# Split float32r products for the mixer's weights in a hybrid decoder layer

## The diff under test

The products of the branch, output and query weights of tiles 0 to 2 are made of three float32r products each: high row by high weight, high row by low weight, low row by high weight. Tile 3 keeps float32 products. The weights come in 24 pieces of 128x1024 per tile in place of 12 of 128x2048, through a ring of 6 slots (8 for tile 3). For each piece of tiles 0 to 2 ScalarE casts a high part into a ring of four, and GpSimd subtracts it from the piece in place. The turned rows of the outputs and of the mixed sum are cast by ScalarE and their low parts made by VectorE; the query products use the high and low parts of the expert layer's input that were made already. Key arrays, which held each key twice with zeros in the other half of the partitions, are held once, and their memsets are gone. The space that this frees holds two of the four high pieces, and two of the four blocks of u are loaded only after the last split product.

```diff
-    m.akT = sb("akT", [P, 2, 4, KEYS])
-    m.bkT = sb("bkT", [P, 2, KEYS])
-    m.ikT = sb("ikT", [P, 2, KEYS])
+    m.akT = sb("akT", [P, 4, KEYS])
...
+    m.bkT = sb("bkT", [P, KEYS])
+    m.ikT = sb("ikT", [P, KEYS])
...
-                    nc.gpsimd.memset(m.akT[:], 0.0)
-                    nc.gpsimd.memset(m.bkT[:], 0.0)
...
-W_PIECES = 12
-W_SLOTS = 4
+W_PIECES = 24
+FROM_BRANCH_B, FROM_BRANCH_A, FROM_OUT, FROM_QUERY = 0, 4, 8, 16
+SPLIT_TILES = NT - 1
+SPLIT_PIECES = SPLIT_TILES * W_PIECES
+W_RING, W_LAST_RING, HIGH_PIECES = 6, 8, 4
...
+    def splits_behind(step):
+
+        if step == UNITS:
+            return list(range(HIGH_PIECES))
+        return [p + HIGH_PIECES for p in products_in(step) if p + HIGH_PIECES < SPLIT_PIECES]
...
             def load(n):
...
+                if n == 2:
+                    sp.wait_ge(s["pieced"], SPLIT_PIECES)
...
+            def split_products(out, pieces, xh, xl, high_ready={}, low_ready={}):
+
+                def by_low(p, c):
+                    if c in low_ready:
+                        pe.wait_ge(*low_ready[c])
+                    for k in range(2):
+                        last = nc.tensor.matmul(out, xl[:, c + k], wh_ring[p % HIGH_PIECES][:, k],
+                                                start=False, stop=(p == pieces[-1][0] and k == 1))
+                    last.then_inc(s["pieced"], 1)
+
+                for n, (p, c) in enumerate(pieces):
+                    pe.wait_ge(s["w_low"], p + 1)
+                    if c in high_ready:
+                        pe.wait_ge(*high_ready[c])
+                    for k in range(2):
+                        nc.tensor.matmul(out, xh[:, c + k], wh_ring[p % HIGH_PIECES][:, k], start=(n == 0 and k == 0), stop=False)
+                        nc.tensor.matmul(out, xh[:, c + k], wl_ring[W_SLOT[p]][:, k], start=False, stop=False)
+                    if n == 1:
+                        by_low(*pieces[0])
+                    if n >= 1:
+                        by_low(p, c)
...
+            def out_product(t, half):
+
+                pieces = [(W_PIECES * t + FROM_OUT + 4 * half + q, 2 * q) for q in range(4)]
+                if t < SPLIT_TILES:
+                    pe.wait_ge(s["rowT_split"], 4 * t + 3)
+                    split_products(bank(m, SIDE + half), pieces, rowT_high, rowT_low,
+                                   {4: (s["mixedT_ready"], 2 * t + 2)}, {4: (s["rowT_split"], 4 * t + 4)})
+                else:
+                    pe.wait_ge(s["mixedT_ready"], 2 * t + 2)
+                    products(bank(m, SIDE + half), pieces, mixedT)
...
+            def high_of_piece(p):
+
+                act.wait_ge(w_loaded[W_SLOT[p]], 16 * W_USES[p])
+                if p >= HIGH_PIECES:
+                    act.wait_ge(s["pieced"], p - HIGH_PIECES + 1)
+                nc.scalar.copy(wh_ring[p % HIGH_PIECES][:], w_ring[W_SLOT[p]][:]).then_inc(s["w_high"], 1)
...
+                for p in splits_behind(step):
+                    high_of_piece(p)
                 if step == len(ALL_UNITS) + 1:
-                    for n in range(UH_COLS):
+                    for n in range(2):
                         u_high(n)
+                if step == len(ALL_UNITS) + 2:
+                    u_high(2)
...
+            for p in range(SPLIT_PIECES):
+                pool.wait_ge(s["w_high"], p + 1)
+                nc.gpsimd.tensor_tensor(wl_ring[W_SLOT[p]][:], w_ring[W_SLOT[p]][:], wh_ring[p % HIGH_PIECES][:].bitcast(F32),
+                                        ALU.subtract).then_inc(s["w_low"], 1)
...
+            def low_of_row(sem, count):
+
+                for k in range(2):
+                    dve.wait_ge(sem, count + k + 1)
+                    high, low = (x[:, 4 * k:4 * k + 4].rearrange("p c t -> p (c t)") for x in (rowT_high, rowT_low))
+                    nc.vector.tensor_tensor(low, bank(m, SIDE + k), high.bitcast(F32), ALU.subtract
+                                            ).then_inc(s["rowT_split"], 1)
...
                             high, low = split[:, 0, :, PLACE[t]], split[:, 1, :, PLACE[t]]
-                            link(nc.vector.tensor_copy(high, headT[:]))
+                            nc.vector.tensor_copy(high, headT[:]).then_inc(s["x_high"], 1)
+                            dve.wait_ge(s["x_high"], t + 1)
```

More of the change, by code:

```diff
@@ L505, in index_sums @@
             def index_sums():
-                for k, (i, lo, hi, _) in enumerate(INDEX_GROUPS):
+                for k, (i, lo, hi, per_bank) in enumerate(INDEX_GROUPS):
                     out = first_score[i]
@@ L510, in index_sums @@
                     for h in range(lo, hi):
-                        relu = relus_of(k)[:, h - lo]
+                        at, b = divmod(h - lo, 2)
+                        relu = relus_of(k)[:, b * per_bank + at]
                         if h == 0:
@@ L638, in turn_out @@
                 key_lo = columns_of(i)
-                halves = [slice(0, HEAD), slice(HEAD, P)]
                 if kind == "small":
[L641 to L644, removed]
+                    nc.scalar.copy(m.bkT[:, key_lo:key_lo + r], ps[:, 0])
+                    nc.scalar.copy(m.ikT[:, key_lo:key_lo + r], ps[:, 1]).then_inc(turned_out, 1)
                 elif kind == "ak":
-                    for k, half in enumerate(halves):
-                        last = nc.scalar.copy(m.akT[half, k, :, key_lo:key_lo + r], ps[half])
-                    last.then_inc(turned_out, 1)
+                    nc.scalar.copy(m.akT[:, :, key_lo:key_lo + r], ps).then_inc(turned_out, 1)
                 else:
@@ L778, in _ @@
                         for h in range(lo, hi):
-                            b, at = divmod(h - lo, per_bank)
+                            at, b = divmod(h - lo, 2)
+                            rows = slice(b * HEAD, (b + 1) * HEAD)
                             last = nc.tensor.matmul(index_scores(k)[:, b, at * w:(at + 1) * w],
-                                                    m.iqT[:, h // 2, tile * P:(tile + 1) * P], m.ikT[:, h % 2, 0:w],
+                                                    m.iqT[rows, h // 2, tile * P:(tile + 1) * P], m.ikT[rows, 0:w],
                                                     start=True, stop=True, skip_group_check=True)
@@ L861, with weight_slots @@
 FIRST_COLUMN = NT * UNITS + TURN_OUTS
-W_PIECES = 12
-W_SLOTS = 4
+W_PIECES = 24
[3 more added lines that the diff above has]
+W_RING, W_LAST_RING, HIGH_PIECES = 6, 8, 4
+def weight_slots():
+    slots, users, before = [], {}, []
+    for p in range(NT * W_PIECES):
+        slot = p % (W_RING if p < SPLIT_PIECES else W_LAST_RING)
+        slots.append(slot)
+        before.append(users.get(slot, -1))
+        users[slot] = p
+        if p < SPLIT_PIECES and p % HIGH_PIECES < W_LAST_RING - W_RING:
+            users[W_RING + p % HIGH_PIECES] = p
+    return slots, before
+W_SLOT, W_USED_BEFORE = weight_slots()
+W_USES = [W_SLOT[:p + 1].count(slot) for p, slot in enumerate(W_SLOT)]
 ROUTE = [0, 1, GATHERED, 2]
@@ L960, in mix_and_route @@
     row = here("row", [P, D])
+    rowT_high = placer(nc, here.at[0])("rowT_high", [P, DC, P], F32R)
     headT = here("headT", [P, DC, P])
+    rowT_low = placer(nc, here.at[0])("rowT_low", [P, DC, P], F32R)
     mixedT = here("mixedT", [P, DC, P])
-    w_low = placer(nc, m.rows_at)("w_low", [P, 2, 4, 512])
-    w_high = here("w_high", [P, 2, 4, 512])
-    w_ring = [w_low[:, 0], w_low[:, 1], w_high[:, 0], w_high[:, 1]]
+    ring_at = [m.rows_at + k * ROW for k in range(4)] + [here.at[0] + k * ROW for k in range(4)]
+    w_ring = [placer(nc, ring_at[k])(f"w_ring{k}", [P, 2, 512]) for k in range(W_LAST_RING)]
+    wl_ring = [placer(nc, ring_at[k])(f"wl_ring{k}", [P, 2, 512], F32R) for k in range(W_RING)]
+    high_at = ring_at[W_RING:] + [m.columns_at + 4 * 4 * KEYS + k * ROW for k in range(2)]
+    wh_ring = [placer(nc, high_at[k])(f"wh_ring{k}", [P, 2, 512], F32R) for k in range(HIGH_PIECES)]
+    here.at[0] += 4 * ROW
     relu_ring = placer(nc, m.relu_at, m.keysT_at)("relu_ring", [P, 4, KEYS])
@@ L1036, in mix_and_route @@
     s = {n: nc.alloc_semaphore("m_" + n) for n in names}
-    w_loaded = [nc.alloc_semaphore(f"piece_loaded{k}") for k in range(W_SLOTS)]
+    w_loaded = [nc.alloc_semaphore(f"piece_loaded{k}") for k in range(W_LAST_RING)]
     u_loaded = [nc.alloc_semaphore(f"u_loaded{k}") for k in range(U_COLS)]
@@ L1057, in phase_of, with products_in @@
         return step - UNITS * (t + 1)
-    def pieces_in(step):
+    def products_in(step):
         out = []
         for t in range(NT):
-            j = phase_of(step, t)
-            first = {BRANCH_B: 0, BRANCH_A: 2, OUT_LEFT: 4, OUT_RIGHT: 6, QUERY_LEFT: 8, QUERY_RIGHT: 10}.get(j)
+            first = {BRANCH_B: FROM_BRANCH_B, BRANCH_A: FROM_BRANCH_A, OUT_LEFT: FROM_OUT, OUT_RIGHT: FROM_OUT + 4,
+                     QUERY_LEFT: FROM_QUERY, QUERY_RIGHT: FROM_QUERY + 4}.get(phase_of(step, t))
             if first is not None:
```

(110 more changed lines are left out.)

30 lines of the change are left out of this document (20 added, 10 removed).

## The computation

```python
y_a = a_out.reshape(bsz, t_pad, A_OUT) @ w_branch_a[layer]
...
y_b = b_out.reshape(bsz, t_pad, B_OUT) @ w_branch_b[layer]
mixed = jax.nn.sigmoid(gate_a) * y_a + jax.nn.sigmoid(gate_b) * y_b
h = h + mixed @ w_out[layer]
hn = rms_norm(h, ffn_norm_gain[layer]).reshape(bsz * t_pad, d_model)
h = h + peer_ffn(hn, peer_w_query[layer], peer_sub_keys[layer], peer_u[layer], peer_v[layer]).reshape(bsz, t_pad, d_model)
...
q = (xb @ w_query).reshape(BLOCK, PEER_HEADS, 2, PEER_HALF)
```

## Where the time went without the edit

| | before |
|---|---|
| time, median of 3 (lowest to highest) | 1721.12 us (1718.68 to 1721.47) |
| profiled execution: its time, its span | 1728.62 us, 1726.8 us |
| mean granted TensorE clock | 0.986 |
| busy: TensorE, VectorE, ScalarE, GpSimd | 1644.9, 1360.4, 688.7, 751.9 us |

### Its profile

One profiled execution on the slowest core, in us unless ns is written; L12 is line 12 of the kernel. 1 busy time (PEld: TensorE's weight loads), 2 busy tenths in 40 slices (PEclk: granted clock), 3 DMA queues, 4 the chain that ended last, 5 costly groups with the idle time before them and its releaser, 6 DMA issues.

```text
span 1726.8 us, 27709 instructions
## 1 busy us (share of the span) xinstructions
PE 1644.9 (95%) x10089; PEld 1460.1 (85%) x10089; DVE 1360.4 (79%) x3130; ACT 688.7 (40%) x1035; POOL 751.9 (44%) x542
## 2 busy tenths in 40 slices
PE   8999988989989999999999999999999999999998
PEld 6778876555656668889998999988999999999998
DVE  5574953757678979999999950995699898998886
ACT  5333334242323333345545643654343333333332
POOL 5243340000000468968776776778564222222220
PEclk9999998999999999999999999999999999999999
DMA  4132313444444799979998999899999999999993
GB/s 167 44 98 74 98 50 122 147 147 147 146 148 137 289 400 325 358 265 335 334 344 269 313 362 361 314 338 367 348 403 361 353 349 350 352 349 347 350 350 132
DMA packets 163402, 455.07 MB, mean 264 GB/s; under 512 B 16337, under 2 KB 50769, under 8 KB 159969
## 3 DMA queue, kind: packets, MB, share of 16 engines
q1 hardware_dynamic: 117040, 285.85, 46.9%
q0 software_dynamic: 46080, 167.79, 26.6%
q10 hardware_dynamic: 176, 0.07, 0.0%
HBM read 413.80 MB, written 39.85 MB: 263 GB/s over the span
## 4 chain that ended last, share of the span: by engine, by line
PE 53%; DVE 18%; DMA 5%; ACT 2%; POOL 2%; issue 2%; SPq 0%; DVEq 0%; ACTq 0%
PE psum L2227 27%; PE psum L1261 6%; PE psum L1337 3%; PE psum L1248 3%; PE psum L1338 3%; PE psum L1339 3%; DVE hot L1997 3%; DMA u<-in_u 3%; DVE rows_sb L1826 3%; DVE hot L1994 2%; PE psum L1156 2%; POOL ul L1622 2%; PE psum L1366 1%; DVE abqT L1826 1%; DVE psum L1875 1%
## 5 line engine op out<-in xcount | busy, mean ns | idle before, releaser
L1622 POOL TENSOR_TENSOR ul<-u,uh 128x1024 fp32r<-128x1024 f32 x128 | 308.5, 2415 | 359.5 <-ACT uh L1529 357.9
L1337 PE MATMUL psum<-split,uh 128*128 128x352 f32 x1024 | 345.5, 337 | 15.1 <-POOL ul L1622 13.4
L1338 PE MATMUL psum<-split,uh 128*128 128x352 f32 x1024 | 333.4, 326 | 0.0
L1339 PE MATMUL psum<-split,ul 128*128 128x352 f32 x1024 | 332.5, 325 | 0.0
L2227 PE MATMUL psum<-wh,vl 128*128 128x352 f32 x1024 | 328.1, 320 | 0.0
L2200 POOL DMA_INDIRECT v_row<-in_v,tri x128 | 154.0, 1203 | 311.0 <-DVE mixed L2299 301.4
L1337 PEld LDWEIGHTS psum<-split,uh 128*128 128x128 f32 x1024 | 194.2, 190 | 22.7 <-POOL ul L1622 18.9
L1529 ACT CAST uh<-u 128x1024 fp32r<-128x1024 f32 x128 | 133.9, 1048 | 170.5 <-DMA u<-in_u 165.2
L1338 PEld LDWEIGHTS psum<-split,uh 128*128 128x128 f32 x1024 | 194.8, 190 | 1.4 <-issue 1.4
L1339 PEld LDWEIGHTS psum<-split,ul 128*128 128x128 f32 x1024 | 195.1, 190 | 0.0
L2227 PEld LDWEIGHTS psum<-wh,vl 128*128 128x128 f32 x1024 | 192.1, 188 | 0.0
(11 more groups left out here) (354 smaller groups left out, 3262.9 us busy)
## 6 DMA issues: line engine op xcount, KB each, us to landing
u<-in_u SPq DMA_DIRECT2D x128, 512.0 KB, 7.0
v<-in_v SPq DMA_DIRECT2D x64, 1024.0 KB, 5.4
act_mat<-act_w SPq DMA_DIRECT2D x128, 176.0 KB
w<-act_mat SPq DMA_DIRECT2D x64, 352.0 KB, 9.4
wraw<-in_w_wide SPq DMA_DIRECT2D x18, 1024.0 KB, 5.1
w_low<-in_w_branch_b SPq DMA_DIRECT2D x8, 1024.0 KB, 5.4
w_high<-in_w_branch_a SPq DMA_DIRECT2D x8, 1024.0 KB, 5.4
w_low<-in_w_out SPq DMA_DIRECT2D x8, 1024.0 KB, 5.3
```

Of the source, the lines that this page charges most:

```text
L1337: nc.tensor.matmul(out, high[:, c], dense_x[0][:, c], start=(c == 0), stop=False)
L1338: nc.tensor.matmul(out, high[:, c], dense_x[1][:, c], start=False, stop=False)
L1339: last = nc.tensor.matmul(out, low[:, c], dense_x[0][:, c], start=False, stop=(c == DC - 1))
L1622: nc.gpsimd.tensor_tensor(ul[:, n % U_COLS], u[:, n % U_COLS], uh[:, n % UH_COLS].bitcast(F32), ALU.subtract).then_inc(s["u_low"], 1)
```

## Measured

Run time went up by 3.0%.

| | before | after |
|---|---|---|
| time, median (lowest to highest) | 1721.12 us (1718.68 to 1721.47) | 1777.05 us (1769.15 to 1778.78) |
| ratio to before, 95% interval | | 1.0301 [1.0272, 1.033] |
| profiled execution: span, mean granted clock | 1726.8 us, 0.986 | 1777.0 us, 0.965 |
| busy: TensorE, VectorE, ScalarE, GpSimd | 1644.9, 1360.4, 688.7, 751.9 us | 1654.7, 1403.3, 752.9, 928.0 us |

The kernel became 3.0% slower, 56 us. The two profiled executions lie 50 us apart (spans of 1726.8 and 1777.0 us), as the one of before took 1728.62 us, 7.5 us above its median. The next two fences are windows of before and after, cut at the four points where TensorE turns the mixers' outputs of tiles 0, 1, 2 and 3 (columns as in the earlier trace rows).

The account below looks back on a forecast made before the run. The previous tile's branch, output and query products were taken to stand in the chain ending last. Sum: -32 + 14 + 6 + 3 + 3 - 1 = -7; with waits partly hidden, 9 us faster: 1712 us, range 1700 to 1725.

Parts of the forecast that it names:

- GpSimd was taken to be idle: Attention of tiles 0 to 2: GpSimd idle, so 24 pieces, 58 us, fit into a tile's 84 to 94 us.
- Products waiting for GpSimd, 14 us: Paired halves, tiles 0 to 2: second half waits some 1.5 us for GpSimd; nine pairs, 14 us back.
- the rival by which the time could end slower: ScalarE in order behind releases and late VectorE add 2 us to each of 18 halves: 1739 us; slower 0.18.
- 32 us less for 18 halves: Branch, output and query products, tiles 0 to 2: each half becomes 5.2 us, 1.8 us less, 32 us in all.
- The third u block (of the expert layer), loaded only after the last split product, 3 us: At the end, ScalarE waits for the third u block's load ahead of the query copy: 3 us.
- VectorE's row parts and the query copies, 9 us: Branch and output pairs wait for VectorE's low part, six times 1 us; three query pairs for a copy, 1 us each.
- Key copies and memsets, 1 us: Fewer key copies and memsets give perhaps 1 us.

## Review

### Why the prediction was wrong

The prediction was 1712 us, 9 us faster; the kernel took 1777 us, 56 us slower, outside the range of 1700 to 1725.

**The step that failed most: GpSimd was taken to be idle, so that the 24 subtractions of a tile, 58 us, fit in and cost only the products that wait for them.** GpSimd's subtractions are the main cause of the loss: without them the kernel took 1736.18 us in place of 1777.05, 41 of the 56 us. Their time did fit, 58 to 59 us per tile. But an idle engine is not free if its work holds up another, and this hold-up had no term in the sum. While one of its 2.5 us subtractions runs, VectorE operations on two SBUF arrays, and some plain ones on one, stand until it ends: the 528-wide index sum took 1596 ns on the mean in place of 765, a scaling of 128x4 elements 1179 in place of 170. With the same kind of subtractions made on a scratch tile that no product waits for, the kernel took 1762.1 us, 26 us more than without them. Cut into four instructions each, they left it at 1.0% above the kernel before (1741.88 us), in place of 2.3%. VectorE's work releases TensorE here, directly and through ScalarE, so its delays reach the kernel's time: on the chain of waits of the three tiles VectorE's pieces were about 45 us long without the subtractions, 74 us with them made on the scratch tile, and 61 us with those cut in four.

**Products waiting for GpSimd, 14 us: about right.** TensorE stood 14.8 us in the changed kernel ahead of products that waited for a low part, in 13 waits and not the nine forecast. Beyond the 26 us, the kernel whose products do wait is 15 us slower (1777.05 against 1762.1). That number is by difference, and rather too large, since a scratch subtraction was shorter. GpSimd's whole part, 41 of 56 us, does not hang on this split.

**ScalarE's casts had no term in the sum.** They stood only in the rival by which the time could end slower. With GpSimd's subtractions gone, leaving out 68 of the 72 took another 13.5 us off (1736.18 to 1722.7). Each cast waits for its piece to be loaded (28.0 us in all in the changed kernel) and for a high piece that a product releases (20.6 us), and ScalarE works in order, so its next step begins only behind that.

**32 us less for 18 halves: too much.** A half, the eight float32 products of 512 columns that make half of an output, took about 7.0 us and was to become 5.2. With high parts standing in for all low parts of weights and rows, four casts in all and the u block out of the way, the kernel was 11 us faster than before (ratio 0.9935). A half took 5.6 us there, which makes about 25 us: the 217 ns per product came from a stretch of 277 instructions of which 50 had fewer than 512 columns, and products of 512 columns start 0.23 us apart. The three tiles became 21 us shorter. With TensorE's work shorter, VectorE's in-order search for maxima stood on the chain in the middle tile, and the first tile's later work began 6 us later.

**The third u block (of the expert layer), loaded only after the last split product, 3 us: too small.** With its cast moved behind the copy of the queries, the kernel took 8.7 us less (1777.05 to 1768.36). The 3 us were put where a 2.84 us stretch of three u casts stood before, but two casts stayed in front and a load of 8.16 us stood ahead of the third.

**VectorE's row parts and the query copies, 9 us: not isolated.** The changed kernel shows TensorE idle for 4.8 us in all ahead of products that waited for row parts, and 1.9 us ahead of query products that waited for the copy. Leaving out the row parts, moving the u block and making the four casts earlier took 0.7% off the kernel with four casts (ratios of 1.0003 and 0.9935), some 12 us, of which 8.7 are the u block's if it counts here as in the changed kernel; the rest, some 3 us, is within the noise of the two ratios.

**Key copies and memsets, 1 us: not isolated.** The first turn of the mixers' outputs came at 314 us in place of 307, late and not early, and at 310 us or later in every run of the change, with GpSimd's subtractions or without; nothing of a gain is seen.

The prediction's own way to end slower, 1739 us, named ScalarE's order and a late VectorE, but not what made VectorE late, and so was 38 us short.

One thing is open: TensorE's granted clock was 0.90, 0.92 and 0.83 in the three tiles after, 1.00, 0.96 and 0.96 before. It goes with the waits, but no run held it fixed, so what part of the 56 us it carries is not told apart. It need not be small: for as many products, TensorE was busy 244.6 us in the three tiles of the changed kernel and 217.1 us where the cheaper products stood nearly alone, at granted clocks of 0.95 to 1.00.

### What to carry to other kernels

Before work is moved to an idle GpSimd, list what VectorE does at the same time: here operations on two SBUF arrays stood until the running GpSimd instruction had ended, and if they release the critical engine, that is paid on the path. Where the work must stay there, shorter instructions cost VectorE less here, even though GpSimd was busy longer; this was tried only where no product waited for GpSimd. And a saving on the busiest engine counts only up to where the next engine's in-order steps take over: a run with the costs left out gives that limit before the split is built.

### What the runs showed of the hardware that was not expected

- Very small VectorE operations are held up too: scalings of 128x4 elements took 1179 ns on the mean, up to 1528, in place of 170. GpSimd's instructions also lasted longer at times, which fits a hold-up the other way: on the chain, four subtractions took 13.01 us at 553.84 us, 3.25 us each, while the mean was 2.54 and the shortest 2.34.
- A GpSimd subtraction of 128x1024 took 2541 ns (median 2387) with two arrays, the result in place of one of them, and 2032 ns (median 1894) with one array as both inputs and output; four such of 128x256 took 4 x 669 = 2676 ns. The means hold the times that were longer beside VectorE.
- At the lower of TensorE's two clocks (1.2 and 2.4 GHz) a product of 512 columns takes nearly twice as long. In the timeline of the changed kernel the starts lie 0.23 us apart from 598 to 601 us, at a granted clock of 1.00. Then come two waits for GpSimd, of 1.69 and 1.06 us, and from 607.0 to 612.5 us, at a granted clock of 0.50, the starts lie 0.43 us apart:

```profile
598.15 0.39 PE L1276 MATMUL psum<-wl_ring,split 128*128 128x512 f32 x1
598.38 0.40 PE L1275 MATMUL psum<-wh_ring,split 128*128 128x512 f32 x1
...
607.03 0.79 PE L1275 MATMUL psum<-wh_ring,split 128*128 128x512 f32 x1 [1.06 <-POOL wl_ring L1744]
607.62 0.63 PE L1276 MATMUL psum<-wl_ring,split 128*128 128x512 f32 x1
608.05 0.63 PE L1275 MATMUL psum<-wh_ring,split 128*128 128x512 f32 x1
608.48 0.63 PE L1276 MATMUL psum<-wl_ring,split 128*128 128x512 f32 x1
```
